# One bias row per chunk of the forgetting keys, and the sample queries times the old states on four column groups

## The chip, the cores and the metric

The kernel runs on one core of one Trainium2 chip. The metric is the device time in microseconds (us) of one execution. Before the change the median of 3 runs is 1267.36 us (1263.92 to 1271.39).

## What is computed

One inference step of a one-layer decoder for a prompt of 1024 tokens and 8 sample sequences of 4 new tokens each (32 sample tokens), all in fp32, model width 1024. The stream feeds one input projection whose columns go to three groups of heads: forgetting attention (4 heads of 64), sparse attention (4 heads of 64, with compressed, selected and window branches) and HGRN2 (4 heads with a 128x128 state). One output projection, a router and a grouped top-2 mixture of 16 experts follow. Two pieces of the reference matter here.

```
# forgetting attention, a block of 128 queries; c = cumulative sum of the log-forget values
s = einsum('bqhd,bkhd->bhqk', q, k) * scale
s = s + qc[..., None] - kc[:, :, None, :]
s = where(kpos[None, :] <= qpos[:, None], s, -inf)      # causal: masks inside the diagonal block
p = softmax(s)

# HGRN2, a chunk (for the samples: 4 tokens of one sequence, S the state that comes in)
o = einsum('bhts,bhsv->bhtv', A, vv) + einsum('bhtd,bhdv->bhtv', qq * exp(b), S)
```

## The kernel before

Each engine has its own instruction stream, written out by hand, and waits for counters that others raise. `E.at(event)` is the counter value at which an event of another engine (or a transfer) has happened; `E.own()` is the value of the engine's own last finished operation; `E.bank/full/free/filled/drained(ring)` hand PSUM banks from TensorE (PE) to the engine that empties them, in two rings of four banks: `vec`, emptied by VectorE (DVE), and `act`, emptied by ScalarE (ACT). In attention three of the `act` banks serve the transposes and one the sums.

**Stages.** The prompt is normalised and turned; the input projection runs (`project`, L743: 8 products of 352 columns a piece); then four HGRN heads, one after the other; then keys and values of the attentions (L778), attention, output projection (L1092), router, experts (L1366 on), and the final norm.

**An HGRN head** (PE stream from L827, ACT from L1485, DVE from L1834, GpSimd (POOL) from L2574). PE makes the values (`project_values`, L753 and L759: the last writes four sample products side by side on four groups of 32 PSUM partitions), then seven levels; in each it projects a piece of the next head (L743) and forms the products of the level (L794, and for the samples L800). In the last level it also turns the decayed keys (L809, L813; `ke_samples` is the tile of the samples' decayed keys, four copies of 32 columns). Then come the products of keys and values (L847), from which DVE chains eight states (L1922), and the new sample states (L853). The outputs wait for the masked products (`AT`, L1885), ACT's copy of them (`own placed`, L1519) and the states: L865 and L866 for the prompt; for the samples L870 (values) and L872, eight products, one for each sequence, with the 128x128 old state `S0[:, b, :]` as weights and 4 query columns. ACT copies the outputs (L1525), squares them, PE sums the squares (L880), ACT makes the root (L1534, L1536), DVE scales (L1943, L1945), and the next head begins. POOL multiplies `qe` (exp of the decay times the queries, L2577), `ke` (L2580, L2582) and one half of each level (L2587).

**Attention** has 64 steps d, an ordered list `PAIRS`: for each head h, for each block i of 128 queries, first the pair (fox, slc) and then (win, cmp). In step d PE forms the scores of d (L999, in chunks of up to 512 keys, for a fox pair in the order fox 0, slc 0, fox 512, slc 512), turns the probabilities of d-2 (L1014) and multiplies the values of d-3 (L1026 to L1041). DVE adds the bias to each chunk and keeps the running minimum (`scores`, L2107: a custom operation with one input in PSUM and one in SBUF, and a read of the accumulator after it), normalises d-1 (L2117, L2119, L2123), and in every other step adds the halves of the sums (L2132). ACT takes the exponents (L1614) and copies the turned probabilities (L1604).

The bias of a fox chunk comes in pieces, each of them one DVE operation:

```python
if kind == "fox":
    off = min(n, i * P - a)
    whole = [(0, off, cumf[h % 2][:, a:a + off])] if off > 0 else []
    return whole + ([(n - P, P, foxdiag[h % 2][:, i, :])] if a + n == L else [])
```

`cumf[h % 2]` is the decay row of head h on all partitions (1024 columns), `foxdiag[h % 2]` the same row with the mask of the diagonal block (`diagmask`) added to each of its 8 blocks. So a chunk that ends on the diagonal has two pieces, unless it is the diagonal block alone (i = 0 and i = 4): i = 1, 2, 3, 5, 6, 7 have one piece more than chunks, 6 for a head and 24 in all. A second piece waits for the first (`E.own()`, its accumulator is the other's start). `foxdiag` is one POOL operation per head over 1024 columns: L2617 for head 0, once DVE has the row (`first_decay_rows`), L2620 for the others, as soon as the row is loaded. The rows of heads 1 to 3 are loaded by SP's queue (`load_decay`, L599, 512 KB each). POOL's other work in attention is clearing two tails of score tiles a head (L2613), after `probs turned` of blocks 6 and 7.

Of the kernel before, what the change touches and what calls it, by code (L numbers as in the profile page):

```python
# [8 lines left out]
I32 = mybir.dt.int32  # L9
# [4 lines left out]
P = 128  # L14
D = 1024
NC = D // P
SEQ = 1024
# [207 lines left out]
def program(nc, ctx, I, O_, known):  # L225
# [66 lines left out]
    shared = z.at  # L292
    b_v, lvmask, reset, bcol, ebl, ke_samples = z.take(512), z.take(7 * HR + 3 * NS, dt=I32), z.take(NTOK), z.take(20), z.take(16), z.take(P)
    hk, hb, ke = (z.take(NTOK) for _ in range(3))
# [27 lines left out]
    strip_w = [z.take(640) for _ in range(2)]  # L322
    cumf, foxdiag = [z.take(1024) for _ in range(2)], [z.take(SEQ, 8) for _ in range(2)]
    Sw = [[zc.take(640), zc.take(CMPW)] for _ in range(2)]
# [111 lines left out]
    def bias_pieces(h, i, kind, a, n):  # L436

        first, L, _ = unit_keys(kind, i)
        if kind == "fox":
            off = min(n, i * P - a)  # L440
            whole = [(0, off, cumf[h % 2][:, a:a + off])] if off > 0 else []
            return whole + ([(n - P, P, foxdiag[h % 2][:, i, :])] if a + n == L else [])
        if kind == "cmp":
            return [(0, n, skew(strip_s[h % 2], 896 - P * i + 31, [16, n]))]
        if kind == "win":
            blocks = local_blocks(i)[a > 0]
            return [(0, n, skew(strip_w[h % 2], WIN - P * i + blocks[0] * P, [2 * P, len(blocks)], [1, P]))]
        return [(0, n, strip_s[h % 2][:, 896 - P * i + a:896 - P * i + a + n])]
# [61 lines left out]
    def _(e):  # L510
# [87 lines left out]
        def load_decay(h):  # L598
            e.dma_start(cumf[h % 2], bcast(decay_rows[8 * h:8 * h + 8], SEQ)).then_inc(*E.moved(f"cumf{h % 2}_in", ("cumf", h)))  # L599

# [111 lines left out]
    def _(e):  # L712
# [68 lines left out]
        def level_products(h, l):  # L781
# [14 lines left out]
            if l >= 5:  # L796
# [4 lines left out]
                last.then_inc(*E.filled("vec", ("level used", h, l)))  # L801

        def turn_decayed_keys(h):
            e.wait_ge(*E.at(("ke", h)))
# [22 lines left out]
        for h in range(H):  # L827
# [3 lines left out]
            for l in range(7):  # L831
                if l == 6:
                    turn_decayed_keys(h)
                project(*in_levels[l])
                if l == 0:
                    level_products(h, 7)
                level_products(h, l)
            for piece in in_levels[7:]:
                project(*piece)
# [28 lines left out]
            e.wait_ge(*E.free("act"))  # L868
            bk = E.bank("act")
            mm(bk[:, 0:NS], V[:, 8, :], ATs, start=True, stop=False)  # L870
            for b in range(DB):
                last = mm(bk[:, 4 * b:4 * b + 4], S0[:, b, :], qe[:, SEQ + 4 * b:SEQ + 4 * b + 4], start=False, stop=b == DB - 1)  # L872
            last.then_inc(*E.filled("act", ("hgrn outputs", h)))
            for piece in in_outputs:
# [535 lines left out]
    def _(e):  # L1410
# [74 lines left out]
        for h in range(H):  # L1485
# [28 lines left out]
            e.copy(KeT[:, 8, :], bk[:, 0:P]).then_inc(*E.drained("act", ("KeT", h)))  # L1514
            for piece in in_levels[6:]:
                projected(*piece)
# [244 lines left out]
    def _(e):  # L1761
# [62 lines left out]
        e.memset(skew(reset, 0, [P, 8]), 0.0).then_inc(*E.done())  # L1824
        e.memset(skew(reset, SEQ, [DS, DB]), 0.0).then_inc(*E.done())
        e.wait_ge(*E.at("attn_in"))
        ts(bcolq[:, 1, :], bcolq[:, 0, :], -HD ** -0.5, None, ALU.mult).then_inc(*E.done())
# [240 lines left out]
        def first_decay_rows(h):  # L2068
            e.wait_ge(*E.own())
            c_ = cumf[h % 2]  # L2070
            for g in range(2):
# [9 lines left out]
        def scores(d):  # L2081
# [5 lines left out]
            if d % 2 == 0:  # L2087
                e.wait_ge(*E.at(("foxdiag", h)))
            if d % 16 == 0:
# [475 lines left out]
    def _(e):  # L2565
# [8 lines left out]
        for h in range(H):  # L2574
            e.wait_ge(*E.at(("ebl", h)))
            e.wait_ge(*E.at(("projected", h, 0)))
            tt(qe, qe, HQs[h % 2], ALU.mult).then_inc(*E.done(("qe", h)))  # L2577
            e.wait_ge(*E.at(("decay to end", h)))
            e.wait_ge(*E.at(("k", h)))
# [28 lines left out]
        for i in range(2):  # L2608
            e.memset(Sw[i][1], 0.0).then_inc(*E.done(("tail cleared", 0, i), "tails zero"))
        for d, (h, i, kinds) in enumerate(PAIRS):  # L2610
            if kinds[0] == "win" and i >= 6 and h + 1 < H:
                e.wait_ge(*E.at(("probs turned", d)))
                e.memset(Sw[i % 2][1][:, 8 * (i % 2) + 7:], 0.0).then_inc(*E.done(("tail cleared", h + 1, i % 2)))  # L2613
            if d % 16 == 0:
                if h == 0:
                    e.wait_ge(*E.at(("cumf", h)))
                    tt(foxdiag[h % 2], cumf[h % 2].rearrange("p (t k) -> p t k", t=8), C["diagmask"].unsqueeze(1).to_broadcast([P, 8, P]), ALU.add).then_inc(*E.done(("foxdiag", h)))  # L2617
            if d % 16 == 9 and h + 1 < H:
                e.wait_ge(*E.at(("cumf", h + 1)))
                tt(foxdiag[(h + 1) % 2], cumf[(h + 1) % 2].rearrange("p (t k) -> p t k", t=8), C["diagmask"].unsqueeze(1).to_broadcast([P, 8, P]), ALU.add).then_inc(*E.done(("foxdiag", h + 1)))  # L2620
        E.stage("p5")
# [92 lines left out]
```

## Time and profile before

| | |
|---|---|
| median of 3 runs | 1267.36 us |
| profiled execution, its own time | 1263.59 us |
| its span (first to last instruction) | 1261.7 us |
| busy: PE, DVE, ACT, POOL | 1133.6, 735.6, 419.0, 172.2 us |
| granted TensorE clock, mean | 0.958 of full speed |
| four HGRN heads | about 74 to 397 us |
| attention | about 540 to 756 us |

The profile gives for each engine the time in which it had an instruction in work. Ends of matmuls are modelled, so that PE can look busy while it waits; the start of the next weight load (PEld) shows it better. DVE, ACT and POOL rows start when the operation is issued and end when it has finished, so that an operation which cannot proceed shows as a long one. An idle gap is shown in brackets with what ended it.

### The profile page before, as it was taken

To read this page: it belongs to the slowest core of one execution; us is meant where nothing else is said; L and a number is where in the kernel's file an instruction comes from. 1 tells how busy PE (TensorE), PEld (TensorE's weight loads), DVE (VectorE), ACT (ScalarE), POOL (GpSimd) and SP (SyncE) were. 2 spreads that over 40 slices of the span, in tenths; PEclk is the share of its full clock that TensorE was granted. 3 is DMA by queue.
4 is the path that set the end of the run, shared out by engine and by line. 5 is a ranking of instruction groups with operands and counts; after the bars stand their busy time and mean duration, and the time that the engine had idled before them with its cause. 6 is when DMAs were issued, how large, how long until landed. Compare 5 with 4: busy or idle time off the path is not lost.

```text
span 1261.7 us, 22191 instructions
## 1 busy us (share of the span) xinstructions
PE 1133.6 (90%) x8047; PEld 675.4 (54%) x8047; DVE 735.6 (58%) x1732; ACT 419.0 (33%) x985; POOL 172.2 (14%) x189
## 2 busy tenths in 40 slices
PE   6999999999999999888788889999829999999970
PEld 4676776867866455666565664545423333333320
DVE  6935665855745012578889773436775443344786
ACT  4322524424323010347777771312301110111431
POOL 0122031210311000210000000000000111112243
PEclk9999999999999999979999999999859999999995
DMA  9851030130201303221620007400467978577994
GB/s 288 263 141 31 21 83 3 37 64 20 85 1 52 122 5 63 97 56 29 171 62 2 18 19 211 140 39 17 144 237 258 339 260 291 210 257 255 345 329 160
DMA packets 127320, 164.84 MB, mean 131 GB/s; under 512 B 32257, under 2 KB 101201, under 8 KB 127222
## 3 DMA queue, kind: packets, MB, share of 16 engines
q1 hardware_dynamic: 112070, 109.91, 28.9%
q0 software_dynamic: 15152, 53.60, 11.7%
q8 instruction: 65, 1.06, 0.4%
q14 instruction: 33, 0.27, 0.1%
HBM read 226.35 MB, written 36.47 MB: 208 GB/s over the span
## 4 chain that ended last, share of the span: by engine, by line
PE 75%; DVE 13%; DMA 4%; issue 3%; ACT 2%; SPq 1%; POOL 0%; DVEq 0%; POOLq 0%; ACTq 0%
PE act L743 18%; PE vec L1366 10%; PE vec L778 8%; PE vec L1092 8%; PE vec L753 5%; PE vec L999 4%; PE act L1014 3%; PE vec L794 2%; DVE arena L2107 2%; PE vec L1379 2%; PE act L1379 2%; DMA arena<-x_rows,arena 2%; PE act L1026 2%; DVE arena L2123 1%; PE act L1039 1%
## 5 line engine op out<-in xcount | busy, mean ns | idle before, releaser
L743 PE MATMUL act<-arena 128*128 128x352 f32 x768 | 236.9, 463 | 1.2 <-ACT arena L1460 1.2
L743 PEld LDWEIGHTS act<-arena 128*128 128x128 f32 x768 | 143.1, 190 | 77.6 <-ACT arena L1460 1.7
L1366 PE MATMUL vec<-arena 128*64 128x512 f32 x768 | 172.8, 601 | 1.6 <-DMA arena<-in_exp_w 1.6
L1092 PE MATMUL vec<-arena 128*128 128x512 f32 x256 | 112.9, 594 | 0.8 <-DVE arena L2132 0.8
L1366 PEld LDWEIGHTS vec<-arena 128*64 128x64 f32 x768 | 53.4, 138 | 101.6 <-issue 99.9
L778 PE MATMUL vec<-arena 128*128 128x512 f32 (+1 forms) x256 | 100.3, 546 | 0.0
L1604 ACT COPY arena<-act 128x64 f32<-128x64 f32 (+7 forms) x256 | 70.9, 361 | 50.6 <-PE act L1014 50.5
L1614 ACT ACTIVATE arena<-arena 128x640 f32<-128x640 f32 (+15 forms) x128 | 82.3, 657 | 10.0 <-DVE arena L2107 9.1
L2457 DVE TENSOR_SCALAR arena<-arena 128x256 f32<-128x256 f32 x24 | 7.1, 296 | 129.3 <-ACT arena L1711 129.3
L1092 PEld LDWEIGHTS vec<-arena 128*128 128x128 f32 x256 | 47.4, 189 | 58.2 <-issue 56.8
L2107 DVE CUSTOM_DVE_ANT_0 arena<-vec,arena 128x128 f32<-128x128 f32 (+6 forms) x168 | 68.9, 430 | 16.1 <-PE vec L999 5.8
L1014 PE MATMUL act<-arena 64*128 64x64 f32 x880 | 45.9, 232 | 34.4 <-DVE arena L2123 23.3
L999 PE MATMUL vec<-arena 64*128 64x512 f32 (+11 forms) x376 | 72.0, 466 | 1.3 <-ACT arena L1575 0.9
L778 PEld LDWEIGHTS vec<-arena 128*128 128x128 f32 x256 | 47.6, 190 | 44.3 <-issue 27.7
L1504 ACT ACTIVATE arena<-arena 128x1024 f32<-128x1024 f32 (+1 forms) x28 | 29.8, 1065 | 123.0 <-DVE arena L1893 123.0
L1014 PEld LDWEIGHTS act<-arena 64*128 64x128 f32 x880 | 37.3, 141 | 53.5 <-DVE arena L2123 36.3
L1892 DVE TENSOR_TENSOR arena<-arena 128x512 f32<-128x512 f32 (+1 forms) x28 | 28.1, 1004 | 58.1 <-PE vec L794 40.7
L753 PEld LDWEIGHTS vec<-arena 128*128 128x128 f32 x512 | 57.8, 192 | 0.8
L753 PE MATMUL vec<-arena 128*128 128x128 f32 x512 | 57.8, 275 | 0.0
L1711 ACT ACTIVATE arena<-vec 128x256 f32<-128x256 f32 x24 | 9.2, 385 | 137.2 <-PE vec L1366 137.2
L2123 DVE TENSOR_SCALAR arena<-arena 128x640 f32<-128x640 f32 (+15 forms) x128 | 52.5, 453 | 2.3
L2587 POOL TENSOR_TENSOR arena<-arena 128x512 f32<-128x512 f32 (+1 forms) x28 | 37.3, 1333 | 106.9 <-ACT arena L1504 106.9
(461 smaller groups left out, 1875.3 us busy)
## 6 DMA issues: line engine op xcount, KB each, us to landing
arena<-in_exp_w SPq DMA_DIRECT2D x192, 512.0 KB
arena<-in_exp_w SPq DMA_DIRECT2D x48, 1024.0 KB
y_rows<-arena POOLq DMA_DIRECT2D x24, 512.0 KB, 6.0
arena<-in_w_in SPq DMA_DIRECT2D x16, 512.0 KB, 6.7
arena<-in_x_prompt SPq DMA_DIRECT2D x8, 512.0 KB, 6.4
x_spill<-arena POOLq DMA_DIRECT2D x8, 512.0 KB, 3.2
arena<-x_spill SPq DMA_DIRECT2D x8, 512.0 KB, 5.1
arena<-in_cache_fox_kv SPq DMA_DIRECT2D x16, 256.0 KB, 3.5
```

Of the source, the lines that this page charges most:

```text
L743: last = mm(bk[:, 0:n], W[k % 2][:, c, m * P:(m + 1) * P], xT[:, c, a:a + n], start=c == 0, stop=c == NC - 1)
L753: last = mm(bk[:, o:o + P], xT[:, c, t * P:(t + 1) * P], W[h % 2][:, c, 3 * P:4 * P], start=c == 0, stop=c == NC - 1)
L778: last = mm(bk[:r, 0:width], xT[:, c, t * P:t * P + r], w[:, c, 0:width], start=c == 0, stop=c == NC - 1)
L999: mm(bk[:, 0:n], q[s, h, i * P:(i + 1) * P], k[:, 0:n], start=True, stop=True).then_inc(*E.filled("vec", *events))
L1014: last = e.transpose(bk[:w, n * 64:n * 64 + 64], score_tiles(d)[j][r, c * P:c * P + w], ident[r, r])
L1092: last = mm(bk[:r], src, Wo[half][:, c, :], start=c == 0, stop=c == NC - 1)
L1366: last = mm(gu_bank[p][o], xgT[p][:, c, o], Wgu[:, slot, c, :], start=c == 0, stop=c == NC - 1)
L1379: last = mm(dn_bank[half][o], hT[p][:, f, o], Wd[:, slot, f, half * 512:(half + 1) * 512], start=f == 0, stop=f == 1)
L1604: ins = e.copy(dst[:, :, q], bk[src[0], src[1] * 64:src[2] * 64].rearrange("p (c n) -> p c n", n=64))
L1614: act(s, s, ACT.Exp, scale=-1.0, bias=sm_[:, least(i, kind, j):least(i, kind, j) + 1], accum_out=sm_[:, j:j + 1]).then_inc(*E.done(("exps" ...
L2107: ins = e.tensor_tensor_reduce(out=out, in0=in0, in1=bias, scale=1.0, scalar=prior, op0=ALU.add, op1=ALU.min, accum_out=sm_[:, col + m[j]: ...
L2123: ts(s, s, sm_[:, 2 + j:3 + j], None, ALU.mult).then_inc(*E.done(("probs", d)))
```

## The change

First part, fox bias. Each head now has two full copies of its decay row, `fox_rows[h % 2][0..1]`, in the room of the two tiles. In copy i % 2 the diagonal mask is added to block i only (`mask_diagonal`), and every fox chunk is one DVE operation with that copy. After the fox scores of block i (i up to 5) POOL copies the plain block i back from the other copy; block i + 2 is masked ahead. SP loads each row twice. For head 0 POOL copies the row (1024 columns) and masks blocks 0 and 1. The scores of block i wait for `diagonal masked` of (h, i) and `row restored` of (h, i - 2).

Second part, samples. POOL copies the 32 sample columns of `qe` into `qe_samples`, 8 blocks of 32 columns, zero but for the 4 columns of that sequence. After the last level PE forms, on four groups of 32 partitions, `qe_samples` (weights, 32 columns) times `S0` (128 columns), 8 products in one bank; ACT copies the 128x128 result into `ke_samples`; and in place of the eight products of L872 PE makes one product of it with `fold`, four stacked 32x32 unit matrices, which sums the four groups and turns the result. DVE makes `fold` once.

```diff
     shared = z.at
-    b_v, ..., ke_samples = ..., z.take(P)
+    b_v, ..., ke_samples, qe_samples, fold = ..., z.take(P), z.take(DB * NS, DB), z.take(NS)
...
-    cumf, foxdiag = [z.take(1024) for _ in range(2)], [z.take(SEQ, 8) for _ in range(2)]
+    fox_rows = [[z.take(SEQ) for _ in range(2)] for _ in range(2)]
...
         if kind == "fox":
-            off = min(n, i * P - a)
-            whole = [(0, off, cumf[h % 2][:, a:a + off])] if off > 0 else []
-            return whole + ([(n - P, P, foxdiag[h % 2][:, i, :])] if a + n == L else [])
+            return [(0, n, fox_rows[h % 2][i % 2][:, a:a + n])]
...
         def load_decay(h):
-            e.dma_start(cumf[h % 2], bcast(decay_rows[8 * h:8 * h + 8], SEQ)).then_inc(*E.moved(f"cumf{h % 2}_in", ("cumf", h)))
+            for copy in fox_rows[h % 2]:
+                e.dma_start(copy, bcast(decay_rows[8 * h:8 * h + 8], SEQ)).then_inc(*E.moved(f"cumf{h % 2}_in", ("cumf", h)))
...
@@ TensorE @@
+        def sample_states(h):
+            e.wait_ge(*E.at(("qe samples", h)))
+            e.wait_ge(*E.at(("s0", h)))
+            e.wait_ge(*E.free("act"))
+            bk = E.bank("act")
+            for c in range(2):
+                for g in range(4):
+                    last = mm(bk[NS * g:NS * g + NS, 0:P], qe_samples[:, 2 * g + c, :], S0[:, 2 * g + c, :], start=c == 0, stop=c == 1)
+            last.then_inc(*E.filled("act"))
...
                 level_products(h, l)
+            sample_states(h)
             for piece in in_levels[7:]:
...
             bk = E.bank("act")
+            e.wait_ge(*E.at(("sample states copied", h)))
             mm(bk[:, 0:NS], V[:, 8, :], ATs, start=True, stop=False)
-            for b in range(DB):
-                last = mm(bk[:, 4 * b:4 * b + 4], S0[:, b, :], qe[:, SEQ + 4 * b:SEQ + 4 * b + 4], start=False, stop=b == DB - 1)
-            last.then_inc(*E.filled("act", ("hgrn outputs", h)))
+            mm(bk[:, 0:NS], ke_samples, fold, start=False, stop=True).then_inc(*E.filled("act", ("hgrn outputs", h)))
...
@@ ScalarE @@
-            for piece in in_levels[6:]:
+            projected(*in_levels[6])
+            e.wait_ge(*E.full("act"))
+            bk = E.job("act")
+            e.copy(ke_samples, bk[:, 0:P]).then_inc(*E.drained("act", ("sample states copied", h)))
+            for piece in in_levels[7:]:
                 projected(*piece)
...
@@ VectorE @@
+        e.tensor_reduce(fold, ident.rearrange("p (g n) -> p n g", g=4), AXX, ALU.add).then_inc(*E.done())
...
-                e.wait_ge(*E.at(("foxdiag", h)))
+                e.wait_ge(*E.at(("diagonal masked", h, i)))
+                if i >= 2:
+                    e.wait_ge(*E.at(("row restored", h, i - 2)))
...
@@ GpSimd @@
+            if h == 0:
+                e.memset(qe_samples, 0.0).then_inc(*E.done())
             tt(qe, qe, HQs[h % 2], ALU.mult).then_inc(*E.done(("qe", h)))
+            if h:
+                e.wait_ge(*E.at(("hgrn outputs", h - 1)))
+            e.wait_ge(*E.own())
+            e.tensor_copy(skew(qe_samples, 0, [NS + DS, DB], [1, DS]), qe[:, SEQ:].rearrange("p (b n) -> p b n", b=DB)).then_inc(*E.done(("qe samples", h)))
...
+        def mask_diagonal(h, i):
+            row = fox_rows[h % 2][i % 2][:, i * P:(i + 1) * P]
+            tt(row, row, C["diagmask"], ALU.add).then_inc(*E.done(("diagonal masked", h, i)))
...
-            if d % 16 == 0:
-                if h == 0:
-                    e.wait_ge(*E.at(("cumf", h)))
-                    tt(foxdiag[h % 2], ...).then_inc(*E.done(("foxdiag", h)))
+            if d == 0:
+                e.wait_ge(*E.at(("cumf", 0)))
+                e.tensor_copy(fox_rows[0][1], fox_rows[0][0]).then_inc(*E.done())
+                e.wait_ge(*E.own())
+                mask_diagonal(0, 0)
+                mask_diagonal(0, 1)
+            if kinds[0] == "fox" and i + 2 < 8:
+                mask_diagonal(h, i + 2)
+                e.wait_ge(*E.at(("scores", d, 0)))
+                used, plain = (fox_rows[h % 2][x][:, i * P:(i + 1) * P] for x in (i % 2, 1 - i % 2))
+                e.tensor_copy(used, plain).then_inc(*E.done(("row restored", h, i)))
             if d % 16 == 9 and h + 1 < H:
                 e.wait_ge(*E.at(("cumf", h + 1)))
-                tt(foxdiag[(h + 1) % 2], ...).then_inc(*E.done(("foxdiag", h + 1)))
+                mask_diagonal(h + 1, 0)
+                mask_diagonal(h + 1, 1)
```

## Rows read from the trace of the kernel before

**Rows 1.** The page, part 4: shares of the chain that ended last.

```profile
PE 75%; DVE 13%; DMA 4%; issue 3%; ACT 2%; SPq 1%; POOL 0%; DVEq 0%; POOLq 0%; ACTq 0%
```

**Rows 2.** Busy time by stretch (us): attention; then granted clock, DMA share, GB/s.

```profile
548.00:756.00 208.00, 172.35 (x2141) 125.76 (x2139) 167.73 (x696) 153.18 (x529) 8.20 (x9) 0.95 0.18 49
```

**Rows 3.** Timeline (start us, us long), end of HGRN head 1, PE and DVE.

```profile
214.11 2.05 PE L847 MATMUL vec<-arena 128*128 128x128 f32 x16
...
215.31 3.10 DVE L1922 SCALAR_TENSOR_TENSOR arena<-arena,vec 128x128 f32<-128x128 f32 x8 [0.40 <-PE vec L847]
...
218.62 0.46 PE L865 MATMUL act<-arena 128*128 128x128 f32 x2 [0.73 <-DVE arena L1922]
...
222.38 1.87 PEld L872 LDWEIGHTS act<-arena 128*128 128x128 f32 x16
...
224.16 4.45 PEld L743 LDWEIGHTS act<-arena 128*128 128x128 f32 x16
...
233.96 1.32 DVE L1943 SCALAR_TENSOR_TENSOR arena<-arena 128x1056 f32<-128x1056 f32 x1 [4.78 <-ACT arena L1536]
```

**Rows 4.** Timeline, start of HGRN head 1: POOL, DVE and weight loads.

```profile
168.69 0.91 POOL L2582 TENSOR_TENSOR arena<-arena 128x128 f32<-128x128 f32 x1
...
169.30 0.38 PEld L759 LDWEIGHTS vec<-arena 128*32 128x32 f32 x16
...
169.87 4.44 PEld L743 LDWEIGHTS act<-arena 128*128 128x128 f32 x16 [0.20 <-issue]
...
171.46 1.50 DVE L1906 TENSOR_TENSOR arena<-arena 128x512 f32<-128x512 f32 x1
174.81 0.49 PEld L794 LDWEIGHTS vec<-arena 128*64 128x64 f32 x14 [0.49 <-issue]
```

**Rows 5.** Timeline, first steps of attention: DVE and POOL.

```profile
537.23 2.69 DVE L2044 TENSOR_TENSOR arena<-arena 128x183 f32<-128x183 f32 x1
537.34 2.36 POOL L2617 TENSOR_TENSOR arena<-arena 128x1024 f32<-128x1024 f32 x1
```

**Rows 6.** POOL's instructions by line and form: busy us, mean ns of one.

```profile
L2609 POOL MEMSET arena<- 128x128 f32 x2 | 0.4, 227 | 0.0
...
L2626 POOL MEMSET arena<- 128x512 f32 x1 | 0.5, 526 | 53.7 <-DVE arena L2132 53.7
```

**Rows 7.** Timeline of attention, DVE: three operations beside POOL's L2620, and undisturbed counterparts.

```profile
565.92 1.12 DVE L2117 SCALAR_TENSOR_TENSOR arena<-arena 128x2 f32<-128x2 f32 x1
...
619.56 2.80 DVE L2123 TENSOR_SCALAR arena<-arena 128x512 f32<-128x512 f32 x2
...
653.39 2.28 DVE L2117 SCALAR_TENSOR_TENSOR arena<-arena 128x2 f32<-128x2 f32 x1
...
672.39 0.64 DVE L2123 TENSOR_SCALAR arena<-arena 128x512 f32<-128x512 f32 x2
...
702.79 0.16 DVE L2117 SCALAR_TENSOR_TENSOR arena<-arena 128x2 f32<-128x2 f32 x1
...
705.31 0.29 DVE L2107 CUSTOM_DVE_ANT_0 arena<-vec,arena 128x128 f32<-128x128 f32 x1 [1.63 <-PE act L1014]
```

**Rows 8.** Busy time by stretch, columns as in rows 2: after the second L2620, and undisturbed.

```profile
624.00:626.00 2.00, 2.00 (x10) 0.96 (x8) 1.32 (x6) 1.19 (x4) 0.00 (x0) 0.50 0.00 0
...
660.00:670.00 10.00, 8.31 (x90) 5.50 (x92) 9.22 (x44) 8.11 (x36) 0.00 (x0) 1.00 0.01 2
...
680.00:700.00 20.00, 16.42 (x233) 12.29 (x234) 18.18 (x69) 15.94 (x46) 0.20 (x1) 1.00 0.10 28
```

**Rows 9.** Timeline, DVE, fox and slc scores of block 3, head 2.

```profile
664.65 0.55 DVE L2107 CUSTOM_DVE_ANT_0 arena<-vec,arena 128x384 f32<-128x384 f32 x1
...
665.53 0.69 DVE L2107 CUSTOM_DVE_ANT_0 arena<-vec,arena 128x512 f32<-128x512 f32 x1
...
666.14 0.16 DVE L2117 SCALAR_TENSOR_TENSOR arena<-arena 128x2 f32<-128x2 f32 x1
```

**Rows 10.** DMA issues: out<-in, queue, count, KB each, median us to landing.

```profile
arena<-decay_rows SPq DMA_DIRECT2D x3, 512.0 KB, 5.1
```

More of the change, by code:

```diff
@@ L292, in program @@
     shared = z.at
-    b_v, lvmask, reset, bcol, ebl, ke_samples = z.take(512), z.take(7 * HR + 3 * NS, dt=I32), z.take(NTOK), z.take(20), z.take(16), z.take(P)
+    b_v, lvmask, reset, bcol, ebl, ke_samples, qe_samples, fold = z.take(512), z.take(7 * HR + 3 * NS, dt=I32), z.take(NTOK), z.take(20), z.take(16), z.take(P), z.take(DB * NS, DB), z.take(NS)
     hk, hb, ke = (z.take(NTOK) for _ in range(3))
@@ L2069, in first_decay_rows @@
             e.wait_ge(*E.own())
-            c_ = cumf[h % 2]
+            c_ = fox_rows[h % 2][0]
             for g in range(2):
@@ L2613, in _ @@
                 e.memset(Sw[i % 2][1][:, 8 * (i % 2) + 7:], 0.0).then_inc(*E.done(("tail cleared", h + 1, i % 2)))
-            if d % 16 == 0:
-                if h == 0:
-                    e.wait_ge(*E.at(("cumf", h)))
-                    tt(foxdiag[h % 2], cumf[h % 2].rearrange("p (t k) -> p t k", t=8), C["diagmask"].unsqueeze(1).to_broadcast([P, 8, P]), ALU.add).then_inc(*E.done(("foxdiag", h)))
+            if d == 0:
[9 more added lines that the diff above has]
+                e.tensor_copy(used, plain).then_inc(*E.done(("row restored", h, i)))
             if d % 16 == 9 and h + 1 < H:
                 e.wait_ge(*E.at(("cumf", h + 1)))
-                tt(foxdiag[(h + 1) % 2], cumf[(h + 1) % 2].rearrange("p (t k) -> p t k", t=8), C["diagmask"].unsqueeze(1).to_broadcast([P, 8, P]), ALU.add).then_inc(*E.done(("foxdiag", h + 1)))
+                mask_diagonal(h + 1, 0)
+                mask_diagonal(h + 1, 1)
         E.stage("p5")
```

## The prediction

> **What bounds the kernel now.** I read the chain that ended last first: TensorE (PE) holds 75% of it, DVE 13%, POOL nothing [rows 1]. Shares say little of one stage, so I then read the two stages that the change touches. In an HGRN head the timeline shows PE going from one group to the next with hardly a gap, except ahead of the outputs, where it waits for the states that DVE chains; that chain began when the first product L847 was there [rows 3]. So what is put ahead of L847 moves everything behind it, and what is taken from L872 is saved in full. In attention PE is busy 172.35 and DVE 167.73 of 208 us [rows 2], but the reader should look at one head from block 1 to block 7: DVE is busy 9.22 of 10 and 18.18 of 20 us [rows 8], the rest being short gaps behind its own operations, while PE has visible gaps. There DVE sets the pace. At the turn from one head to the next it doesn't: it stands idle 1.63 us, waiting for PE [rows 7].
>
> **Samples.** L872 takes 222.38 to 224.16, 1.78 us for 16 weight loads (each fp32 product is two), 0.11 us each [rows 3]. The fold is one product, two loads: 0.22. Saved: 1.56 a head. Added ahead of L847 is a group of the very shape of L759: 16 loads of 32 columns, 128 columns each, 0.57 us from its start to the next group's [rows 4]. The states' chain and with it L865 begin 0.57 later. Net 0.99 a head, **-4.0** for four. The lower bound of the group's price is 0.38, its own loads, the upper 16 x 0.11 = 1.78 (no overlap of the column groups): -4.7 to +0.9.
> What comes late next? ACT's copy of 128 columns lies where ACT waits for masked products, and delays L1519 by at most its own length, far ahead of 218.62; the squares and the root follow the outputs and move with them, and DVE has 4.78 us of idle time before L1943 [rows 3]. POOL's memset, wait and 32-column copy sit between L2577 and L2580, so L2580, L2582 and the first level move back by some 0.4 us (an estimate from the 0.227 of a memset [rows 6], twice); through them DVE's L1906, which ends at 172.96, when PE takes its product at 174.81 [rows 4]: cover 1.85 us. Nothing, then; if the cover went, 0.4 a head. PE's new waits name what POOL did at the head's start and a load of before it. The `fold` is one small DVE operation before the first head, where PE projects; nothing.
>
> **POOL's long additions go.** A 1024-column addition takes 2.36 us [rows 5]. The rows show what it does to DVE: L2117, a 2-column operation that takes 0.16, takes 1.12 and 2.28, and the two L2123 take 2.80 instead of 0.64 [rows 7]; L2044 takes 2.69 [rows 5]. Each ends with POOL's operation. Where DVE is the bound this is lost: 0.96 for the first, 2.16 for the second. The second also stood PE still, after which its granted clock was 0.50, the level of 1.2 GHz, from 624 to 626 [rows 8]: half of 2 us, 1.0. The third fell on a turn of heads: 2.12 less the 1.63 of idle there, 0.5. Sum **-4.6**.
>
> **Pieces go.** In block 3 the two fox pieces take 664.65 to 665.53, 0.88 us; one of 512 columns takes 665.53 to 666.14, 0.61 [rows 9]. 0.27 saved, 24 times, all in the blocks where DVE is the bound: **-6.5**. If PE and ACT were as close behind as DVE is ahead, nothing.
>
> **POOL's short operations come.** 24 restoring copies and 32 masks, and this speaks against the change. The copy starts when the last fox piece is done, and the next block's mask follows with no wait. Neither is in the trace. A memset of 128 columns takes 0.227 [rows 6]; the addition takes 2.36 for 1024 [rows 5], 0.295 for 128 by proportion; L2582 is one of 128 columns and takes 0.91 [rows 4], beside a DVE addition. So 0.23 to 0.91 for either; I take 0.25 and 0.38, near the lower end, since L2582 shared its time. POOL then works for about 0.1 + 0.63 = 0.73 us behind the fox scores. DVE meanwhile has the last slc chunk, which took its normal time beside POOL; its cover is 0.61 at 512 columns [rows 9], some 0.5 in the mean of blocks 1 to 5 (an estimate: chunks of 128 to 512 columns). L2117 is then held 0.23: 20 x 0.23 = 4.6. In block 4 of three heads the two masks of the next head stand behind it: 6 x 0.38 = 2.3. Block 0 has idle time. Together **+6.9**; bounds 0 and 33.9 (20 x 1.42 + 6 x 0.91).
> By the Trainium skill (SBUF — State Buffer, two separate sides; who interferes with whom) DVE and GpSimd share one port pair as an exclusive lock, held for the whole instruction, against DVE operations with two SBUF inputs or in a two-port mode; the long L2117 and L2123 of [rows 7] agree, and L2107, with one input in PSUM, would stay free. By that rule alone every new POOL operation is a possible stall.
>
> **Start of attention.** The first scores wait for L2617, 2.36 [rows 5]. Now: a copy of 1024 columns (between twice the memset of 512, 1.05 [rows 6], and 2.36; I take 1.2, a one-input operation being nearer the memset), a wait of 0.1 and a mask of 0.38: 1.7. **-0.6**, bounds -0.9 and +1.0.
> The Trainium skill (GPSIMD Engine Reference, Elementwise) gives 1.03 cycles of 1.2 GHz an element for bodies of up to two operations; by it, as an estimate, the copy is 0.9 and the term -0.9. No row shows it.
>
> **Loads.** Three more of 512 KB, 5.1 us to land [rows 10], in a stage whose DMA share is 0.18 [rows 2]. The row of head 2 then lands a few microseconds later, and POOL waits for it in block 4 of head 1 with the masks of block 7 behind; these are needed five steps on. SP's strips behind it have most of a head. Nothing; if that cover went, a few microseconds once.
>
> **Sum.** -4.0 - 4.6 - 6.5 + 6.9 - 0.6 = -8.8. Against the profiled execution's 1263.6 that is 1254.8; the median of the runs shown is 3.8 higher, so in medians 1267.4 - 8.8 = 1258.6.
>
> **Rivals.** What a measurement can tell from no change is 0.5%, 6.3 us.
> (a) The short POOL operations fall beside work that they don't hold, for POOL answers quickly and slc covers them: -15.7, 1251.7. For: in two of three cases in [rows 7] only one DVE operation was held. Against: the mask starts late in the cover. 0.17.
> (b) PE and ACT take over as soon as DVE is relieved, so the pieces bring nothing, while the stalls still cost: -2.3, 1265.1. For: PE's 172.35 beside DVE's 167.73 [rows 2]. Against: DVE has no idle time in [rows 8]. 0.14.
> (c) Slower: POOL's short operations at L2582's 0.91 [rows 4], holding DVE's L2117 in blocks 1 to 5 of every head. With x for one, the cost is 20 (2x - 0.4) + 6x: 33.9 at 0.91, so +18.2, 1285.6. It passes the other terms' 15.7 at x = 0.52, and 22.0 (slower by over 0.5%) at 0.65. 0.09.
> (d) The second part doesn't do what it says: the column groups don't run beside each other, or the new wait costs what the fold saves: 0 for it, -4.8, 1262.6. Against: [rows 4]. 0.05.
> My forecast 0.55, of which 0.12 lies within 6.3 us, since contention of 9.4 is enough. Faster by over 0.5%: 0.43 + 0.17 = 0.60. Within: 0.12 + 0.14 + 0.05 = 0.31. Slower: 0.09. The range runs from below (a) to past (b), 1250 to 1268; (c) and a tenth more stay outside. The clock is in it: one spell at half speed costs about 1 us, and where it falls can shift.
>
> **What would show it.** L872 gone, a 0.6 us group ahead of L847, each head some 1.0 us shorter. In attention L2107 with 188 operations instead of 212; no L2123 or L2117 of over 2 us; in blocks 1 to 5 an L2117 or L2119 lengthened by 0.1 to 0.4 us, more in block 4; POOL's masks near 0.38 and copies near 0.25. I am wrong if the masks are above 0.5, if DVE waits for `row restored`, or if new idle time of DVE behind PE eats the pieces.

## The result and the profile after

The changed kernel took 1250.39 us in the median (1249.1 to 1251.74, 4 runs), against 1265.64 for the kernel before beside it: a ratio of 0.9861, with an interval from 0.9834 to 0.9889, so 17.6 us faster (14 to 21); the two medians themselves lie 15.2 apart. Forecast were 8.8, to 1258.6. A second comparison (e9 below) gave 0.9902 (0.9869 to 0.9935), 12.4 us (8 to 17). The direction was right, the size was not. The intervals of the two comparisons overlap, so that they differ is not shown.

The chain of the changed kernel (page, part 4), as [rows 1]:

```profile
PE 77%; DVE 12%; DMA 3%; issue 3%; ACT 2%; SPq 1%; POOL 1%; DVEq 0%; POOLq 0%; ACTq 0%
```

The shares have hardly moved, the span has, from 1261.7 to 1247.3 us. The end of HGRN head 1 (timeline, weight loads and DVE), as [rows 3]:

```profile
212.06 0.38 PEld L809 LDWEIGHTS act<-arena 128*32 128x32 f32 x16
212.64 1.86 PEld L857 LDWEIGHTS vec<-arena 128*128 128x128 f32 x16 [0.20 <-issue]
...
213.84 3.10 DVE L1936 SCALAR_TENSOR_TENSOR arena<-arena,vec 128x128 f32<-128x128 f32 x8 [0.83 <-PE vec L857]
...
217.11 0.30 PEld L875 LDWEIGHTS act<-arena 128*128 128x128 f32 x2 [1.53 <-DVE arena L1936]
...
220.90 0.30 PEld L882 LDWEIGHTS act<-arena 128*128 128x128 f32 x2
...
221.12 2.96 PEld L742 LDWEIGHTS act<-arena 128*128 128x128 f32 x11
```

L809 is the new group, L857, L875 and L742 are the former L847, L865 and L743. From the states' products to the outputs it is 4.47 us, as before. From the outputs (L875) to the next piece (L742) it is 4.01 us, where it was 5.58 (218.58 to 224.16, weight loads): 1.57 saved. The fold (L882) takes its 0.22. From the last level's sample products (212.00) to L857 it is 0.64, where it was 0.20 (213.91 to 214.11): the group adds 0.44. Net 1.13 a head.

POOL's and DVE's work in attention (groups by line, busy us and mean ns of one), the changed kernel:

```profile
L2635 POOL TENSOR_TENSOR arena<-arena 128x128 f32<-128x128 f32 x32 | 14.6, 467 | 5.3 <-DMA arena<-decay_rows 5.2
L2651 POOL COPY arena<-arena 128x128 f32<-128x128 f32 x24 | 7.0, 292 | 84.5 <-DVE arena L2123 84.5
...
L2643 POOL COPY arena<-arena 128x1024 f32<-128x1024 f32 x1 | 1.1, 1137 | 0.0
```

```profile
L2139 DVE TENSOR_SCALAR arena<-arena 128x640 f32<-128x640 f32 (+15 forms) x128 | 51.2, 444 | 2.2
L2133 DVE SCALAR_TENSOR_TENSOR arena<-arena 128x2 f32<-128x2 f32 x64 | 12.7, 198 | 1.2 <-ACT arena L1627 0.9
```

The masks are longer than I took them (0.467, or 0.41 from start to start, for 0.38), the copies a little (0.29 for 0.25). Yet L2133, the former L2117, is held little: 198 ns in the mean. (A hold is the time by which an operation lasts longer than it does undisturbed.) The next view shows why. Head 2, blocks 2 to 4, DVE and then POOL (timelines):

```profile
648.24 0.55 DVE L2123 CUSTOM_DVE_ANT_0 arena<-vec,arena 128x384 f32<-128x384 f32 x1
648.72 0.08 DVE L2123 DVE_READ_ACCUMULATOR2_ANT arena<- 128x1 f32 x1
648.72 0.39 DVE L2133 SCALAR_TENSOR_TENSOR arena<-arena 128x2 f32<-128x2 f32 x1
...
652.82 0.69 DVE L2123 CUSTOM_DVE_ANT_0 arena<-vec,arena 128x512 f32<-128x512 f32 x1
653.43 0.08 DVE L2123 DVE_READ_ACCUMULATOR2_ANT arena<- 128x1 f32 x1
653.43 0.25 DVE L2133 SCALAR_TENSOR_TENSOR arena<-arena 128x2 f32<-128x2 f32 x1
...
659.38 0.37 DVE L2133 SCALAR_TENSOR_TENSOR arena<-arena 128x2 f32<-128x2 f32 x1
659.78 0.17 DVE L2135 RECIPROCAL arena<-arena 128x2 f32<-128x2 f32 x1
659.99 0.83 DVE L2139 TENSOR_SCALAR arena<-arena 128x512 f32<-128x512 f32 x2
```

```profile
644.66 0.29 POOL L2651 COPY arena<-arena 128x128 f32<-128x128 f32 x1 [2.01 <-DVE arena L2123]
644.91 0.46 POOL L2635 TENSOR_TENSOR arena<-arena 128x128 f32<-128x128 f32 x1
648.39 0.29 POOL L2651 COPY arena<-arena 128x128 f32<-128x128 f32 x1 [3.02 <-DVE arena L2123]
648.63 0.45 POOL L2635 TENSOR_TENSOR arena<-arena 128x128 f32<-128x128 f32 x1
...
659.27 1.50 POOL L2635 TENSOR_TENSOR arena<-arena 128x128 f32<-128x128 f32 x3
```

The holds are 0.23 (648.72), 0.09 (653.43) and, in block 4 with three masks in a row, 0.21 and 0.19 (0.37 for 0.16, and 0.83 for the 0.64 of [rows 7]). In block 1 L2133 was issued at 644.85, before POOL's mask at 644.91, and took 0.16; in block 5 both operations were over in time. So a row of POOL operations doesn't keep DVE out from its first to its last; DVE comes in between two of them. All 15 lengthened L2133 of this trace say the same: each ended 0.02 us behind the one POOL operation that was in work when it was issued, whether or not the next had been issued meanwhile. In blocks 1 to 5 that makes 0.7 us a head, where I had 1.7. Four of the 15 are at the starts of heads (0.04 to 0.21), where I had put nothing.

**Spells at half clock.** Two stretches each (columns as in rows 2; before the last two columns the granted clock), the first steps of attention and the rest, of the kernel before, of the changed one, and of e1, whose attention is that of the kernel before:

```profile
539.80:566.00 26.20, 21.15 (x149) 15.72 (x151) 17.42 (x86) 12.36 (x58) 1.33 (x1) 0.67 0.10 26
566.00:756.40 190.40, 155.26 (x2022) 113.20 (x2020) 156.92 (x643) 145.14 (x491) 6.87 (x9) 0.98 0.19 50
```

```profile
533.70:560.00 26.30, 21.91 (x154) 16.27 (x154) 17.26 (x80) 12.50 (x58) 3.57 (x11) 0.68 0.20 52
560.00:740.90 180.90, 152.25 (x2022) 111.34 (x2018) 149.89 (x599) 144.59 (x491) 17.58 (x51) 1.00 0.22 58
```

```profile
535.20:561.00 25.80, 20.91 (x147) 15.54 (x147) 17.01 (x82) 12.16 (x57) 0.00 (x0) 0.67 0.09 25
561.00:755.80 194.80, 159.55 (x2026) 117.47 (x2023) 155.57 (x646) 145.73 (x492) 8.26 (x10) 0.96 0.19 49
```

Every trace has a long stretch at 1.2 GHz in the first steps: 17.1 us in the kernel before, the changed one, e1, e2, e8 and e9, 13.7 in e3 to e7, e10 and e12, and 17.1 in three parts in e11. So the 17 us that an expectation below gives to every trace are not quite right. Later spells last 3.4 or 6.8 us each, in numbers that differ from trace to trace. Summed over stretches of 2 us, as 2 x (1 - granted clock) x length, the time at half clock was 23.9 before and 34.1 in e1, and the same attention took 216.6 and 220.6 us: 0.4 us for each. The changed kernel gives the same price again: 207.2 us with 17.0, and 210.0 with 23.9 in e9. Head by head the price is less even, 0.2 to 0.6 between the kernel before and e1. Three spells of 3.4 us that stand alone between block 1 and block 7 of a head cost 1.4 us (before), 1.5 (e9) and 1.8 (e2), 0.41 to 0.53 for each microsecond. The table takes 0.4 us off for each microsecond beyond 17, so that single profiles can be compared; for a row that is far from 17 the correction is uncertain by a quarter of itself or more. "Attention" runs from DVE's first score to the first weight product of the output projection, "HGRN" from the first head's values to the first product of keys and values.

| kernel | HGRN | attention | at half clock | attention at 17 |
|---|---|---|---|---|
| before | 336.6 | 216.6 | 23.9 | 213.8 |
| changed | 332.1 | 207.2 | 17.0 | 207.2 |
| e1 samples only | 332.1 | 220.6 | 34.1 | 213.8 |
| e2 fox only | 336.6 | 209.2 | 20.5 | 207.8 |
| e3 no short operations | 332.1 | 204.5 | 17.1 | 204.5 |
| e4 two pieces | 332.1 | 215.5 | 27.3 | 211.4 |
| e5 before, no long additions | 336.6 | 214.6 | 27.3 | 210.5 |
| e6 long operation back | 332.1 | 220.8 | 37.6 | 212.6 |
| e7 late masks | 332.1 | 209.3 | 27.2 | 205.2 |
| e8 states later | 330.3 | 207.2 | 17.1 | 207.2 |
| e9 changed again | 332.1 | 210.0 | 23.9 | 207.2 |
| e10 both moved | 330.3 | 209.0 | 27.2 | 204.9 |
| e11 before, doubled scores | 336.6 | 215.6 | 17.0 | 215.6 |
| e12 changed, doubled scores | 332.1 | 214.7 | 20.5 | 213.3 |

The span's 14.4 us are then: HGRN 4.5, start of attention 0.8 (129.2 to 128.4 us from the first product of keys and values to the first score), attention 6.6, spells 2.8, less 0.3 for the stretches ahead of HGRN and behind attention. These two vary from trace to trace without the change, 72.6 to 76.9 and 504.1 to 508.8 us, so whole times say less than the stages.

**Stretches at full clock.** The correction can be avoided. Between block 1 and block 7 of a head, from its third to its fifteenth L2133 (L2117 before; the stretch holds the scores of blocks 2 to 7, with five second pieces where there are two), many traces have no time at half clock at all. Where attention is the same, these stretches repeat to 0.03 us in most pairs of traces (changed, e8 and e9), and differ by 0.2 to 0.4 at the worst (e2 from these, e1 from before, e7 from e10). Two of them, head 2 of the changed kernel and of e3, by their first and last operation (timelines, DVE):

```profile
646.84 0.16 DVE L2133 SCALAR_TENSOR_TENSOR arena<-arena 128x2 f32<-128x2 f32 x1
...
683.65 0.16 DVE L2133 SCALAR_TENSOR_TENSOR arena<-arena 128x2 f32<-128x2 f32 x1
```

```profile
648.90 0.16 DVE L2131 SCALAR_TENSOR_TENSOR arena<-arena 128x2 f32<-128x2 f32 x1
...
684.98 0.16 DVE L2131 SCALAR_TENSOR_TENSOR arena<-arena 128x2 f32<-128x2 f32 x1
```

| at full clock, us | head 1 | head 2 | head 3 |
|---|---|---|---|
| before (head 2), e1 (heads 2, 3) |  | 37.40, 37.61 | 37.25 |
| e5 two pieces, no long addition, no mask | 37.25 | 37.39 | 37.26 |
| e4 two pieces, short operations | 37.58 | 37.99 |  |
| changed, e8, e9 | 36.76 to 36.79 | 36.81, 36.83 | 36.61 to 36.63 |
| e2, the same attention | 36.54 |  | 36.97 |
| e3 one piece, no short operations | 36.08 | 36.08 | 36.26 |
| e7, e10 late short operations | 36.65, 36.44 | 36.09, 36.08 | 36.08 |
| e6 long operation in head 1 | 38.86 |  | 36.62 |

An empty place is a stretch with a spell or, for the kernel before and e6, with a long operation. The experiments below are read from both tables.

### The profile page after: what moved, and what is told of

It is laid out like the page before. It is cut to its first block, busy times and chain, and to the rows that moved or that the text cites. A ratio compares the mean times of both kernels' runs of the same rounds, so it can differ in the third digit from the quotient of the medians.

```text
span 1247.3 us, 22260 instructions
## 1 busy us (share of the span) xinstructions
PE 1127.9 (90%) x8055; PEld 669.3 (54%) x8055; DVE 722.9 (58%) x1685; ACT 419.9 (34%) x989; POOL 185.3 (15%) x247
## 4 chain that ended last, share of the span: by engine, by line
PE 77%; DVE 12%; DMA 3%; issue 3%; ACT 2%; SPq 1%; POOL 1%; DVEq 0%; POOLq 0%; ACTq 0%
PE act L742 19%; PE vec L1375 11%; PE vec L777 8%; PE vec L1101 8%; PE vec L752 5%; PE vec L1008 3%; PE act L1388 2%; PE vec L1388 2%; PE act L1023 2%; PE vec L793 2%; DVE arena L2123 2%; PE act L1035 2%; DVE arena L2139 1%; DMA arena<-x_rows,arena 1%; PE act L1048 1%
## 5 line engine op out<-in xcount | busy, mean ns | idle before, releaser
L742 PE MATMUL act<-arena 128*128 128x352 f32 x768 | 237.0, 464 | 0.0
L742 PEld LDWEIGHTS act<-arena 128*128 128x128 f32 x768 | 143.4, 190 | 76.4 <-issue 1.2
L2123 DVE CUSTOM_DVE_ANT_0 arena<-vec,arena 128x128 f32<-128x128 f32 (+7 forms) x144 | 63.7, 465 | 14.9 <-PE act L1023 3.7
L1906 DVE TENSOR_TENSOR arena<-arena 128x512 f32<-128x512 f32 (+1 forms) x28 | 19.5, 696 | 61.5 <-PE vec L793 40.8
L2139 DVE TENSOR_SCALAR arena<-arena 128x640 f32<-128x640 f32 (+15 forms) x128 | 51.2, 444 | 2.2
```

The costliest lines, as they stand in the source:

```text
L742: last = mm(bk[:, 0:n], W[k % 2][:, c, m * P:(m + 1) * P], xT[:, c, a:a + n], start=c == 0, stop=c == NC - 1)
L2123: ins = e.tensor_tensor_reduce(out=out, in0=in0, in1=bias, scale=1.0, scalar=prior, op0=ALU.add, op1=ALU.min, accum_out=sm_[:, col + m[j]: ...
L2139: ts(s, s, sm_[:, 2 + j:3 + j], None, ALU.mult).then_inc(*E.done(("probs", d)))
```

## The experiments

**e1 and e2, each part alone.** e1 has `cumf`, `foxdiag` and the pieces of the kernel before, e2 the eight products of L872. The expectations set three explanations of the larger gain against each other, defined in that of e2: Theory 1 (short operations cost less than forecast), Rival 2 (removed pieces bring more) and Rival 3 (the long additions' stalls cost more).

> Samples' part alone, fox bias as before. All theories agree here: each head loses 1.56 us of the eight products and gains a group of 0.4 to 0.57 us ahead of L847, so 1.0 to 1.15 us a head, 4.0 to 4.6 us in all: about 1261.3 us against a before of 1265.6. If the part brought nothing, the same time as before; if more than 6 us, part of the change's gain in attention comes from a shift in time (transfers, clock) and not from the fox part.

> Fox part alone, samples as before. Theory 1 (POOL's short operations cost about 3 us, not 6.9; the other terms as forecast: -4.6, -6.5, -0.6): 8.7 us faster than before, about 1257. The two parts add up, so with the samples' part 13 to 15 us. Rival 2 (short operations cost 6.9 as forecast, and removed pieces bring about 10.5) and rival 3 (the long additions' stalls cost about 8.5, by the clock that they lower) give the same 8.7 to 11 us; the next runs tell them apart. The sum as forecast would be 4.8 us, about 1261.

e1: 1263.73 us, ratio 0.9971 (0.9946 to 0.9996), 3.7 us; HGRN 332.1. e2: 1256.37, 0.9933 (0.9904 to 0.9961), 8.5 us. The parts add up (3.7 + 8.5 beside the 12.4 of e9) and don't touch each other's stage: e1 has the changed kernel's HGRN and the former attention (213.8 at 17), e2 the reverse to within 0.6 us. e1 also brought the spells to light.

**e3, no short operations.**

```diff
-            if kinds[0] == "fox" and i + 2 < 8:
-                mask_diagonal(h, i + 2)
...
-                e.tensor_copy(used, plain).then_inc(*E.done(("row restored", h, i)))
...
-                mask_diagonal(h + 1, 0)
-                mask_diagonal(h + 1, 1)
```

> The changed kernel without POOL's restoring copies and without its masks but for blocks 0 and 1 of head 0 (the causal mask within the diagonal blocks is left out). DVE and PE do the same operations. Theory 1: 2.5 to 3.5 us faster than the changed kernel, about 1247.5; L2133 of 0.16 us everywhere. Rival 2: 6 to 7 us faster, about 1244. Rival 3: 2.5 to 3.5 us as well.

1254.47 us, 0.9917 (0.9889 to 0.9945), where 1247.5 was expected: by the whole time no gain over the changed kernel, in either of its comparisons. This trace began HGRN at 76.9 us and took 508.8 behind attention. Attention itself took 204.5 us, 2.7 less. DVE's two lines in it:

```profile
L2137 DVE TENSOR_SCALAR arena<-arena 128x640 f32<-128x640 f32 (+15 forms) x128 | 50.3, 437 | 2.2
...
L2131 DVE SCALAR_TENSOR_TENSOR arena<-arena 128x2 f32<-128x2 f32 x64 | 10.1, 158 | 1.1 <-ACT arena L1627 0.9
```

12.7 - 10.1 = 2.6 us of holds on the first, 51.2 - 50.3 = 0.9 on the second. The 54 short operations that are gone (two masks of head 0 stay) cost 2.7 us, not 6.9. The stretches at full clock give 0.69, 0.73 and 0.35 us for heads 1 to 3, each to within the 0.2 to 0.4 named above; counted from the start of head 2 to that of head 3, turn included, it is 0.24 (48.15 to 47.91), so part of the holds seems to be made up at the turn. Between 1 and 3 us in all, then, and Rival 2's 6 to 7 us are out.

**e4, the pieces back.**

```diff
-            return [(0, n, fox_rows[h % 2][i % 2][:, a:a + n])]
+            off, row = min(n, i * P - a), fox_rows[h % 2][i % 2]
+            whole = [(0, off, row[:, a:a + off])] if off > 0 else []
+            return whole + ([(n - P, P, row[:, i * P:(i + 1) * P])] if a + n == L else [])
```

> The changed kernel, but each fox chunk that ends on the diagonal is again taken in two pieces, from the same row (24 more DVE operations, 212 in all). Theory 1: 6.5 us slower than the changed kernel, about 1257; the short operations may fall a little better under the cover, 6 at least. Rival 2: 9 us slower or more, about 1260. Rival 3: 6.5 us. If PE and ACT were close behind, 2 to 4 us.

1262.32 us, 0.9962 (0.9935 to 0.9989): by the whole time above all the expectations, 1257 and 1260. Attention 215.5, 8.3 slower than the changed kernel, with 10.2 us more at half clock; at 17 us of half clock 211.4, 4.2 slower, less than 6.5. At full clock it is 0.8 and 1.2 us for five pieces, 0.2 each. The whole time would fit Rival 2; the stages don't, and e3 and e5 decide.

**e5, the long additions taken from the kernel before**, for heads 1 to 3.

```diff
-            e.dma_start(cumf[h % 2], ...)
+            for row in (cumf[h % 2], foxdiag[h % 2].rearrange("p t k -> p (t k)")):
+                e.dma_start(row, ...)
...
-                tt(foxdiag[(h + 1) % 2], ...).then_inc(*E.done(("foxdiag", h + 1)))
```

> The kernel before, without POOL's long addition for heads 1 to 3: the row is loaded twice and the second copy is used unmasked (the causal mask within the diagonal blocks of heads 1 to 3 is left out). It prices the three stalls in the place where they were. Theory 1: 4.6 us faster than before, about 1261. Rival 3 (the stalls also lower the clock, in more runs than the profiled one): 7 to 9 us faster, about 1257.5. Rival 2: 4.6 us.

1264.69 us, 0.9975 (0.9951 to 0.9999), 3.2 us (0.1 to 6.2). Attention at 17: 210.5, so the three stalls cost 3.3 us apart from the clock; forecast without the clock 3.6. Rival 3's 7 to 9 us are outside. This trace had more time at half clock than the kernel before, 27.3 us, though the stalls are gone. And e5 differs from e3, in attention, by the 24 pieces alone, with no short operation in heads 1 to 3 of either: 210.5 - 204.5 = 6.0 us, forecast 6.5. Of the measured difference of 10.1 us the correction takes 4.1, so the stretches at full clock are the better witness: 1.17, 1.31 and 1.00 us for five pieces, 0.23 each, 5.6 for 24. With the short operations there the pieces are worth 4.2, so that the short operations cost 0.9 beside two pieces and 2.7 beside one (at full clock 0.33 and 0.60 a head beside 0.69 and 0.73). Why is not shown: the holds of L2133 are nearly the same in both, 2.5 and 2.6 us.

**e6, a long operation back in the changed kernel**, 1024 columns times ones, ahead of the next head's first mask.

```diff
                 e.wait_ge(*E.at(("cumf", h + 1)))
+                tt(*[fox_rows[(h + 1) % 2][0].rearrange("p (t k) -> p t k", t=8)] * 2, C["ones"].unsqueeze(1).to_broadcast([P, 8, P]), ALU.mult).then_inc(*E.done())
+                e.wait_ge(*E.own())
                 mask_diagonal(h + 1, 0)
```

> The changed kernel with one long POOL operation more for each of heads 1 to 3 (1024 columns times ones, ahead of the first mask of the next head, in block 4), 2.4 us each. Theory 1: each holds an L2133 or L2139 in block 4 for about 2 us where DVE is the bound, 3 x 2 = 6 us slower than the changed kernel, about 1256.5. Rival 3: more than 8 us slower, for PE stands still and its clock falls after each. If such a stall were covered: under 2 us.

1265.14 us, 0.9991 (0.9967 to 1.0015); attention 220.8 with 37.6 at half clock, the most of all. Its second one (timeline, DVE and POOL):

```profile
615.51 3.10 DVE L2139 TENSOR_SCALAR arena<-arena 128x640 f32<-128x640 f32 x2
615.63 2.63 POOL L2654 TENSOR_TENSOR arena<-arena 128x1024 f32<-128x1024 f32 x1 [3.23 <-DMA arena<-decay_rows]
```

An undisturbed pair of 640 columns takes 0.70. At 17 us of half clock the three cost 5.4, 1.8 each, near the 6 expected. The one shown above cost 2.10 us at full clock (38.86 for 36.76), for a hold of 2.40. So a stall costs nearly its length where DVE is the bound. The measured difference in attention is 13.6 us, but not all of it comes from the stalls: of the five later spells two, of 3.4 us, began at or within 3 us behind the end of a long operation (564 and 670 us), one came near the end of attention, and the two longest, of 6.8, at turns of heads, where e7 has such spells with no long operation in it. That a stall brings a spell is thus suggested by some cases; the stall shown above brought none.

**e7, late masks.** POOL's copy and mask wait for DVE's last normalise.

```diff
-                mask_diagonal(h, i + 2)
                 e.wait_ge(*E.at(("scores", d, 0)))
+                if d:
+                    e.wait_ge(*E.at(("probs", d - 1)))
+                mask_diagonal(h, i + 2)
```

> The changed kernel, but POOL's copy and mask wait until DVE has normalised the step before (L2139 done), so that they run beside DVE's next scores, whose inputs are one in PSUM and one in SBUF. Theory 1: the holds of L2133 and L2139 vanish but for those of the turn of heads and block 4's third mask; 2 to 3 us faster than the changed kernel, about 1248. Rival 2: 5 to 6 us faster. If DVE now waits for the masks or restored rows: slower.

1253.85 us, 0.9879 (0.9836 to 0.9923), where 1248 was expected. L2133's mean fell to 161 ns, attention at 17 to 205.2, 2.0 less; but its profile had 27.2 us at half clock and took 209.3. At full clock heads 2 and 3 take 36.09 and 36.08 us, as in e3, which has no such operations: all 56 are still there, and once they stand elsewhere they cost nothing in these two heads (in head 1, at 36.65, most of the cost is still there). This is the strongest evidence that the price is that of the holds. The whole time doesn't show it.

**e8, the samples' group behind L853.** `sample_states(h)` stands behind L853's two products, ScalarE's copy behind `softplus(h + 1)`.

> The changed kernel, but PE forms the samples' group behind L853 (the new sample states), where it waits for the chained states, and ScalarE copies the result behind its softplus. If the group's 0.5 us lay on the path ahead of L847, as the forecast has it: 4 x 0.5 = 2 us faster than the changed kernel, about 1248.4, heads 79.0 us apart. If it was hidden: no change. If ScalarE's later copy delays the outputs: slower.

1251.0 us, 0.9885 (0.9841 to 0.9928); the whole time, expected at 1248.4, doesn't show a gain. HGRN 330.3 us, 1.8 less: the group's 0.45 a head did lie on the path, as forecast, and can be hidden where PE waits for the states.

**e9 to e12.** e10 is e7 and e8 together. e11 and e12 add, to the kernel before and to the changed one:

```diff
+                for _ in range(1 if i <= 2 else 0):
+                    mm(bk[:, 0:n], q[s, h, i * P:(i + 1) * P], k[:, 0:n], start=True, stop=True)
                 mm(bk[:, 0:n], q[s, h, i * P:(i + 1) * P], k[:, 0:n], start=True, stop=True).then_inc(*E.filled("vec", *events))
```

> The changed kernel, unaltered, beside the next three on one chip. The traces so far show spells of TensorE at the granted clock 0.50 (1.2 GHz) in attention, mostly behind a turn of heads, and in attention's length 0.4 us for each microsecond at that level: the kernel before took 216.6 us from the first score to the output projection with 23.9 us at half clock, the samples' part alone, with the same attention, 220.6 with 34.1. Corrected to the 17 us that every trace has in its first steps, before is 213.9 and after 207.2. Clock theory: a new profile of the changed kernel gives 207.2 if it has no later spell, and 0.4 us more per microsecond of one; its median is again 14 to 17 us below before, for it has fewer spells. If spells are equally frequent in both, the ratio is about 0.990, since 12 us remain.

> Both rearrangements together: POOL's copy and mask behind the normalise of the step before, and the samples' group behind L853. Head distance 79.0 us (HGRN 330.3 in place of 332.1), attention 205.3 at the least, corrected for the clock; so 3.7 us faster than the changed kernel, about 1247, unless a spell at half clock comes (the first of the two had 10 us of them, and lost what it had won).

> The kernel before, but PE forms each score chunk of blocks 0 to 2 twice (same result, same bank), some 2 us more work for PE per head, most of it where it waits. Clock theory: behind the turns of heads the clock stays at 1.00, the half-clock time in attention is that of the first steps plus at most the spell behind the long addition, and attention takes 214 to 217 us in spite of the added work, where the same attention has taken 216.6 and 220.6. Rival (the length varies for another reason, transfers say): spells as before, attention 2 to 6 us longer than before.

> The same doubling in the changed kernel. Clock theory: where the changed kernel has no spell, the added work can only cost: 207 to 210 us of attention, the same time or up to 3 us slower than the changed kernel of this call; if its runs do have spells in part, the scatter of its runs shrinks.

e9: 1254.34 us, 0.9902, the number expected if spells are as frequent in both kernels; this trace did have later spells (23.9), and 210.0 us is what the price of 0.4 gives. e10: 1250.71 us, 0.9878 (0.9844 to 0.9912), 3.6 us below e9 on the same chip, as expected, though the intervals overlap; by stages 1.8 from HGRN and 2.3 from attention at 17. It has the lowest median of the four. e11: 1268.07 us, 1.0003 (0.9978 to 1.0028): 17.0 at half clock and 215.6 us, both in the range of the clock theory, but no gain in the whole time. e12: 1260.64 us, 0.9954 (0.9927 to 0.9982), 6.3 slower than e9, where at most 3 was expected: attention 214.7, where 207 to 210 was expected, and a spell of 6.8 us behind the first steps. PE's added work isn't covered in the changed kernel, and it didn't keep the spells away. What sets them off is not settled.

## Why the prediction missed

- **What bounds the kernel** held: PE in HGRN, DVE in blocks 1 to 7 of attention.
- **Samples**, -4.0: -4.5. The group cost 0.44 a head (0.45 by e8), not the 0.57 taken from L759, nearer its lower bound of 0.38. It follows products with weights of the same 32 columns, which L759 doesn't; that this is the reason was not tested.
- **Long additions go**, -4.6, of which 1.0 for the clock: -3.3 at equal half-clock time against 3.6. Right.
- **Pieces go**, -6.5: -6.0 by e5 and e3, -5.6 by the stretches at full clock. Right, and rival (b), in which they bring nothing, is out.
- **Short operations come**, +6.9: +2.7 by e3, and 0.35 to 0.73 a head at full clock. This is the step that failed. The masks were even longer than I took them. Wrong was the way in which holds were added up: I let POOL's operations in a row keep DVE out to their end, 0.38 for each further mask of block 4, where DVE came in between two (holds of 0.21 and 0.19); and I spread one mean hold of 0.23 over five blocks, where two of the five had none, since DVE's operation was issued first or POOL was through. The argument that they cost by holding DVE was right: e7 moves them and the cost goes. Rival (a), at a chance of 0.17, had the price at nothing, which is nearer to what was measured than mine, but there is contention.
- **Start of attention**, -0.6 (the terms given add up to -0.7): -0.8, the long copy taking 1.14 for 1.2.
- **Loads**: POOL waited 5.2 us for a row in block 4 of head 1, and nobody waited for POOL there. Right. (DVE waited for POOL's masks once, 1.5 us at the start of attention, which is in the term before.)
- **The clock**: I gave a spell about 1 us and kept it within the range. A spell of 3.4 us cost 1.4 to 1.8, and their number differs by more than one. With the terms as measured, -4.5 - 3.3 - 6.0 + 2.7 - 0.8 = -11.9, the kernel is at 1255.5 from the forecast's 1267.4. The first comparison's 17.6 has 5.7 us more (2 to 9 by its interval), of which its profiles show 2.8 as fewer spells; the rest is unexplained and within the noise. The second one's 12.4 has nothing more. With the short operations at +2.7 the forecast's own sum would have been -13.0, between the two comparisons. Whether the change makes spells rarer is open: traces with its attention had 0, 3.4, 0 and 6.8 us of later half clock (changed, e2, e8, e9), those with the attention of before 6.8 and 17.1; but e7 and e10, whose attention differs from it only in where the short operations stand, had 13.7, and e5, without the stalls, had 13.7 too.

## What to carry over

Many short operations on the engine that shares a port are not the same as one long one: price each by the chance that it is already at work when the other engine's contending operation is issued, and don't add those in a row. Merge small operations on the pacing engine, even if this gives work to an idle one. Where clock spells come and go, compare stretches that ran at full clock in both traces; here they repeat to 0.03 us in most pairs and to 0.4 at the worst, and settled what the whole times did not. Where there is none, a comparison at equal time at half clock is an estimate.

## What was not expected of the hardware

- A microsecond at 1.2 GHz instead of 2.4 cost about 0.4 us of attention, in the kernel before (4.0 us for 10.2) and in the changed one (2.8 for 6.9), and 0.41 to 0.53 in three single spells.
- POOL's 32-column copy took 0.49 to 0.56 us and its 1024-column copy 1.14; a copy of 128 columns took 0.29 and an addition 0.47, of 1024 columns 2.36.
- By the Trainium skill (SBUF — State Buffer, two separate sides), who starts first gets the port pair for a whole instruction. The trace agrees instruction by instruction: L2133 issued 0.06 us ahead of a mask took its 0.16, and behind one it waited no longer than that one mask, ending 0.02 us behind it. The long additions of the kernel before held L2117 in the same way: it ended 0.02 us behind them, too.
